# The first group's value projections moved ahead of the first q and gate, with 40 warm-up matmuls for 16

### What is the reference?

```python
proj = jnp.einsum('bsd,de->bse', x, w_in)
q, k, v, g = jnp.split(proj, 4, axis=-1)
...
    z = jnp.einsum('bhqd,bhkd->bhqk', qb, kb).astype(jnp.float32) * scale
    past = jnp.arange(q1)[None, :] < jnp.arange(q0, q1)[:, None]
    log_1mb = jnp.where(past, jax.nn.log_sigmoid(-z), 0.0)
    rev_cs = lax.cumsum(log_1mb, axis=log_1mb.ndim - 1, reverse=True)
    log_w = jax.nn.log_sigmoid(z) + rev_cs - log_1mb
    w = jnp.where(past, jnp.exp(log_w), 0.0)
    outs.append(jnp.einsum('bhqk,bhkd->bhqd', w.astype(v.dtype), vb))
...
y = jnp.einsum('bse,ed->bsd', o * jax.nn.silu(g), w_out)
return layer_norm(DEEPNORM_ALPHA * x + y, ln_g, ln_b)
```

### What was edited?

For the first group of two pairs the load of the value weights is issued before the last x tile (this core's own rows) and before the q and gate weights; their copies and subtractions are moved in the same way on ScalarE, VectorE and GpSimd. In `STEPS` the first three of the eight value projections of that group come before the first `qg`; the others, the splits and the transposes are laid out anew around them, and the group ends with the same last step. The warm-up has 40 matmuls.

```diff
-WARM_UP = 16
+WARM_UP = 40
...
-    steps = [("first", 0, 0), ("k_read", 0, 0), ("k_read", 0, 1), ("split_w", 2, K_), ("qg", 0, 0), ("qg", 0, 1),
-             ("v", 0, 0), ("turn_qg", 0, 0), ("split_w", 1, QG_), ("v", 0, 1), ("v_read", 0, 0), ("z", 0, 0),
-             ("z", 0, 1), ("v", 0, 2), ("z", 0, 2), ("k_read", 1, 0), ("k_read", 1, 1), ("v", 0, 3), ("v_read", 0, 1),
-             ("qg", 1, 0), ("qg", 1, 1), ("split_w", 2, QG_), ("v", 0, 4), ("turn_qg", 1, 0), ("v", 0, 5),
-             ("v_read", 0, 2), ("turn_w", 0, 0), ("v", 0, 6), ("turn_w", 0, 1), ("turn_w", 0, 2), ("v", 0, 7),
-             ("v_read", 0, 3), ("split_w", 1, V_)]
+    steps = [("first", 0, 0), ("k_read", 0, 0), ("k_read", 0, 1), ("split_w", 2, K_), ("v", 0, 0), ("v", 0, 1),
+             ("v_read", 0, 0), ("v", 0, 2), ("qg", 0, 0), ("qg", 0, 1), ("v", 0, 3), ("turn_qg", 0, 0),
+             ("v_read", 0, 1), ("split_w", 1, QG_), ("v", 0, 4), ("z", 0, 0), ("z", 0, 1), ("v", 0, 5), ("z", 0, 2),
+             ("k_read", 1, 0), ("k_read", 1, 1), ("v_read", 0, 2), ("qg", 1, 0), ("qg", 1, 1), ("split_w", 2, QG_),
+             ("v", 0, 6), ("turn_qg", 1, 0), ("turn_w", 0, 0), ("v", 0, 7), ("v_read", 0, 3), ("turn_w", 0, 1),
+             ("turn_w", 0, 2), ("split_w", 1, V_)]
...
-            for n in range(1, KT + 1):
+            for n in range(1, KT):
                 load_x(n)
                 if n in PIECE_AFTER:
                     for p in range(GROUP):
                         load_piece(p, PIECE_AFTER[n])
+            load_w(0, V_)
+            load_x(KT)
             load_w(0, QG_)
-            load_w(0, V_)
...
-            for n in range(1, KT + 1):
+            for n in range(1, KT):
                 x_high(n)
                 if n in PIECE_AFTER:
                     for p in range(GROUP):
                         piece_high(p, PIECE_AFTER[n])
+            w_high(0, V_)
+            x_high(KT)
             w_high(0, QG_)
-            w_high(0, V_)
...
-            for n in range(1, KT + 1):
+            for n in range(1, KT):
                 x_low(n)
+            w_tail_low(0, V_)
+            x_low(KT)
             w_tail_low(0, QG_)
-            w_tail_low(0, V_)
...
+            w_low(0, V_)
             w_low(0, QG_)
-            w_low(0, V_)
```

### What did one profiled run look like?

One profiled execution on the slowest core, in us unless ns is written; L12 is line 12 of the kernel. 1 busy time (PEld: TensorE's weight loads), 2 busy tenths in 40 slices (PEclk: granted clock), 3 DMA queues, 4 the chain that ended last, 5 costly groups with the idle time before them and its releaser, 6 DMA issues.

```text
span 294.7 us, 4276 instructions; the slowest of 8 cores (289.3 to 294.7 us)
## 1 busy us (share of the span) xinstructions
PE 269.6 (91%) x1708; PEld 244.2 (83%) x1708; DVE 158.2 (54%) x227; ACT 134.1 (46%) x240; POOL 104.5 (35%) x61
## 2 busy tenths in 40 slices
PE   4899499999999999999979999999989999998590
PEld 4788399999888999988859999888769999886380
DVE  0365234972559903225967705117958534468846
ACT  2663628554476435317516244319426154447120
POOL 1440564260954506172604114342605052353300
PEclk9799869999999999999979999999979999999697
DMA  5989680405123201200530103001960203200002
GB/s 117 288 306 257 217 274 13 142 1 216 48 98 142 73 0 41 103 0 2 214 142 3 71 2 142 0 2 22 290 260 2 71 13 131 71 3 1 0 2 71
DMA packets 7220, 28.40 MB, mean 96 GB/s; under 512 B 800, under 2 KB 1696, under 8 KB 5664
## 3 DMA queue, kind: packets, MB, share of 16 engines
q1 hardware_dynamic: 7200, 28.12, 29.5%
HBM read 27.59 MB, written 0.52 MB: 95 GB/s over the span
## 4 chain that ended last, share of the span: by engine, by line
PE 69%; DVE 9%; DMA 8%; issue 7%; ACT 4%; POOL 1%; SPq 0%; DVEq 0%; ACTq 0%
PE ps L438 30%; PE ps L381 18%; PE ps L462 7%; DMA x_raw<-in_xT 5%; DVE keep L815 5%; PE ps L538 5%; PE ps L499 3%; PE ps L515 3%; DMA w_raw<-in_w_qg 3%; PE ps L556 3%; ACT w_hi L597 1%; POOL w_lo L946 1%; DVE wt L837 1%; ACT x_hi L597 1%; ACT take L679 1%
## 5 line engine op out<-in xcount | busy, mean ns | idle before, releaser
L946 POOL TENSOR_TENSOR w_lo<-w_raw,w_hi 128x2048 fp32r<-128x2048 f32 (+2 forms) x18 | 63.3, 3518 | 96.4 <-ACT w_hi L597 96.3
L438 PE MATMUL ps<-w_hi,x_hi 128*128 128x256 f32 x256 | 73.4, 287 | 0.0
L438 PE MATMUL ps<-w_hi,x_lo 128*128 128x256 f32 x256 | 72.5, 283 | 0.0
L438 PE MATMUL ps<-w_lo,x_hi 128*128 128x256 f32 x256 | 72.5, 283 | 0.0
L438 PEld LDWEIGHTS ps<-w_lo,x_hi 128*128 128x128 f32 x256 | 49.3, 193 | 0.3
L438 PEld LDWEIGHTS ps<-w_hi,x_hi 128*128 128x128 f32 x256 | 49.3, 192 | 0.3
L438 PEld LDWEIGHTS ps<-w_hi,x_lo 128*128 128x128 f32 x256 | 49.1, 192 | 0.0
L381 PE MATMUL ps<-x_hi,w_hi 128*128 128x512 f32 x112 | 45.6, 417 | 3.4 <-ACT x_hi L597 3.4
L381 PE MATMUL ps<-x_hi,w_lo 128*128 128x512 f32 x112 | 44.3, 406 | 0.0
L381 PE MATMUL ps<-x_lo,w_hi 128*128 128x512 f32 x112 | 44.1, 405 | 0.0
L815 DVE TENSOR_TENSOR_SCAN keep<-keep,first 128x512 f32<-128x512 f32 (+1 forms) x24 | 37.3, 1554 | 4.5 <-ACT take L679 4.4
(11 more groups left out here) (99 smaller groups left out, 413.4 us busy)
## 6 DMA issues: line engine op xcount, KB each, us to landing
w_raw<-in_w_qg SPq DMA_DIRECT2D x8, 1024.0 KB, 5.0
w_raw<-in_w_v SPq DMA_DIRECT2D x4, 1024.0 KB, 6.2
w_raw<-in_w_out SPq DMA_DIRECT2D x8, 512.0 KB, 6.1
x_raw<-in_xT SPq DMA_DIRECT2D x7, 512.0 KB, 7.6
w_raw<-in_w_k SPq DMA_DIRECT2D x6, 512.0 KB, 5.0
x_raw<-in_xT SPq DMA_DIRECT2D x2, 256.0 KB, 6.5
x_raw<-in_xT_own SPq DMA_DIRECT2D x1, 512.0 KB, 5.9
x_raw<-in_ln_g SPq DMA_DIRECT2D x1, 512.0 KB, 7.6
```

The costliest lines, as they stand in the source:

```text
L438: mm = nc.tensor.matmul(ps[:, PROJ[kt // 2 % 2], at:at + V_COLS], x, w, start=(k == 0 and product == 0), stop=(k == KT - 1 and product == 2))
L946: nc.gpsimd.tensor_tensor(w_lo[:, cols], w_raw[:, cols], w_hi[:, cols].bitcast(F32), ALU.subtract).then_inc(w_split[part], 1)
```

### What were the times without the change?

| | |
|---|---|
| median of three runs | 298.43 us (297.68 to 298.76) |
| span of the profiled execution, slowest core (core 0) | 294.7 us |
| spans of the eight cores | 289.3 to 294.7 us |
| TensorE matmuls busy | 269.6 us, 91% of the span |
| VectorE, ScalarE, GpSimd busy | 158.2, 134.1, 104.5 us |
| 16 warm-up matmuls | from 1.22 us, 3.66 us long |
| first projection matmul | 8.25 us |
| granted TensorE clock from 8.20 to 11.00 us | 0.50 |
| granted TensorE clock from 11.00 to 20.00 us | 0.98 |

### Did it help?

Change in run time: +1.7%.

The changed kernel took 302.12 us (301.61 to 304.59, 4 runs) against 298.28 us before (4 runs): a ratio of 1.0168, 95% interval [1.0099, 1.0237]. The ratios in this document are estimates of their own and not quotients of two medians; here the medians give 1.013 (3.84 us), and elsewhere the two differ by 0.2% or less. It is slower by 1.3 to 1.7%, a little above the range that was forecast. The profiled execution is the longest of the four, 304.59 us, with a span of 302.8 us on its slowest core, core 3; the eight spans are 294.1 to 302.8 us.

A forecast was written before the change was run, and what follows sets the result against it. The prediction took the kernel, between first keys and first q and gate, as bound by the weights' loads and splits; +0.3 us at the start and 0.9 to 1.3 at the first turn gave 299.6 us, range 295.2 to 302.0.

The forecast's parts named there:

- this wait: First value products wait for the first keys' read, behind ScalarE's copy and VectorE's split of the q and gate weights.
- the start of the first value matmul: After the first keys on TensorE: forecast at 36.3 us, against 35.97 before, +0.3.
- the landing of the q and gate weights: Last of the three loads: put near 32.5 us, a queue gap earlier than the 34.02 of the last load before.
- the whole sum: Landing near 32.5 plus copy 1.91, VectorE's part 1.23 and key subtraction 0.68 gives 36.3 us for the first value matmul.
- +0.3, with the idle time and the low clock as before: At the first value matmul: start 36.3 against 35.97 us, with TensorE's 4.13 us idle and 0.50 clock unchanged.
- what they speed up there ends in the same wait: At the start: the added warm-ups fit in idle time, and their gain is lost in the wait before the value products.
- VectorE's part of the split: VectorE's share of splitting the q and gate weights, ahead of the first keys' subtraction: priced at 1.23 us.
- The waits further on: At the first turn: 10.4 us of matmuls against VectorE's 11.8 us, a new wait of about 1.3 us, at most partly hidden.
- +0.9 to 1.3: The new wait at the first turn as summed: about 1.3 us, at most partly hidden, so 0.9 to 1.3 us.

### Why was the prediction wrong?

**The main cause.** The value projections were brought forward, but the banks that they write into hold the first keys, and the read of those keys still stood in the queues of ScalarE and VectorE behind the q and gate weights, which the change made the last of three loads. With that read alone moved ahead of the copy of the q and gate weights the kernel took 295.84 us, 0.9942 [0.9907, 0.9977] of the time before, where the change took 1.0168 [1.0099, 1.0237] and, measured again, 1.0149 [1.0101, 1.0197]. So the loss is gone when this one wait is. Set against the change as measured, that is worth about 2% (1.0149 / 0.9942 = 1.021; each ratio is to the kernel before on its own chip); set against the change with 16 warm-ups, the nearest kernel on the same chip (299.23 us), it is 3.4 us.

**What was right.** The forecast named this wait, and its place. It put the start of the first value matmul at 36.3 us; the traces show 35.2 to 38.2 us, 36.54 on average. It put the landing of the q and gate weights near 32.5; their copy began at 30.7 to 33.7, at 32.0 on average. On six of the eight cores the whole sum holds, from a copy at 32.3 us to a restart at 36.2 on average; the other two are told below.

**The step that failed: "+0.3, with the idle time and the low clock as before".** The start was compared with one core, the slowest of the profiled execution, which restarted at 35.97 us after 4.13 us of idle time and then ran at a granted clock of 0.50. The other seven restarted at 33.0 to 36.1 us after 1.9 to 3.8 us, and only two more of them fell to 0.50. Over the eight cores the restart went from 35.18 to 36.54 us, +1.4, and the idle time from 2.90 to 5.14 us, and all eight cores now went on at 1.2 GHz. Summing one minus the granted clock over the slow stretch at the restart gives 0.81 us lost per core before and 2.05 us after, +1.24. With 30 useless matmuls in the idle time, seven of eight cores kept 2.4 GHz, and the kernel took only 1.0033 [0.9994, 1.0072] of the time before, though not on the chip of the changed kernel's repeat. The Trainium skill (TensorE: Matmul & The Clock Gate, What's actually happening) describes a gate between these two levels, set by how busy TensorE has recently been; the traces agree, with 0.50 on every core of the changed kernel after 4.1 to 6.1 us of idle time, and 1.00 kept on every core where the idle time was 0 to 1.6 us because the keys were read earlier.

**The warm-ups, "what they speed up there ends in the same wait".** It did end there, but the wait is idle time, and more of it can cost clock: the first keys end 0.9 us earlier (31.40 for 32.28 us on average). What is gained is clock at the start: before, the granted clock fell to 0.50 between 7.5 and 9.0 us on five of eight cores, behind the idle time after the 16 warm-ups; with 40 it fell there on no core of any trace. In the kernel before, 40 warm-ups for 16 made no difference (0.9995 [0.9965, 1.0025]) although the clock fell on all eight cores in the trace; a core's mean span rose by 0.6 us. A likely reason, not shown, is that the slowest core sets the time and that some cores were already that slow: three were in the trace before, whose chip is not on record. In the changed kernel 16 warm-ups gave 1.0058 [1.0021, 1.0095], against 1.0149 and 1.0168 with 40. As measured, the two parts together cost more than each alone. How much of that difference is the warm-ups' own stays open: the kernel with 16 and the repeat of the one with 40 ran on different chips, and on the second one the q and gate weights landed about 1 us later (their copy began at 32.7 us on average, against 31.7).

**A term that was missing: VectorE blocked by GpSimd.** The forecast priced VectorE's part of the split at 1.23 us. In the new order the own rows' subtraction starts while GpSimd splits the value weights, and takes 3.40 us: it begins at 30.76 on core 3 and ends at 34.16, 1.08 us after GpSimd's instruction of 29.66 to 33.08. VectorE then reaches its part of the q and gate split just after GpSimd has begun its own (34.08 and 33.98), and this one takes 3.37 us. On the two cores where that happened the value products started at 36.91 and 38.19 us, after the two longest idle times, 6.05 and 6.09 us. The Trainium skill (SBUF — State Buffer, Who interferes with whom) says that a VectorE instruction with two inputs in SBUF contends with a GpSimd instruction that reads SBUF, and that the one issued first holds the other up; the rows agree, since VectorE's part took 1.23 us where it began 0.04 us ahead of GpSimd (29.62 and 29.66) and 3.37 us where it began 0.10 us behind; GpSimd's own instruction took 3.42 us in the first case and 2.38 us in the second. By that order alone the read of the keys moves by 2.1 us. With the read of the keys moved ahead, none of this arose (1.2 to 1.3 us on every core, for the own rows and for VectorE's part), so that run takes away the wait and this delay together.

**The waits further on, forecast as 1.3 us at the first turn (the first transposing of the attention weights).** By the first turn TensorE had indeed waited 1.3 us, but 1.0 us of it earlier, for GpSimd's split of the second q and gate weights, and only 0.3 to 0.4 us for the keys at the turn itself. What was missed is a third wait, of 0.4 to 2.5 us, 1.2 on average, at the third turn. Its chain on core 3 of the changed kernel, in the order GpSimd, the queue of the loads (this line merges two loads; the first is issued at 64.00), ScalarE, VectorE, TensorE:

```profile
59.38 4.60 POOL L949 TENSOR_TENSOR w_lo<-w_raw,w_hi 128x2048 fp32r<-128x2048 f32 x1 [20.53 <-ACT w_hi L598]
...
64.00 13.70 SPq L321 DMA_DIRECT2D w_raw<-in_w_qg  x2
...
70.78 1.92 ACT L598 ACTIVATE w_hi<-w_raw 128x2048 fp32r<-128x2048 f32 x1 [3.19 <-DMA w_raw<-in_w_qg]
...
75.34 0.68 DVE L839 TENSOR_TENSOR wt<-ps,wt 128x512 fp32r<-128x512 f32 x1
...
76.17 0.63 PE L516 MATMUL ps<-ident,take 128*128 128x128 f32 x4 [1.60 <-DVE wt L839]
```

The second q and gate weights are split later, at 59.38 to 63.98; only then can the third pair's be loaded into their place (64.00, landing at 70.76); ScalarE stands 3.19 us at that copy, with the second pair's q behind it; VectorE's next parts come late, and the turn with them. This order of steps alone, with the loads and the warm-ups of before, took 1.0043 [1.0011, 1.0074] of the time before; there the third wait stood on only two cores of eight (0.8 and 0.9 us). So it does not come of the order alone, and what else sets it stays open.

**The sum.** Up to the first key matmul of the third pair the eight cores went from 68.9 to 74.1 us on average, +5.15: +1.36 of later restart, +2.26 of waits after it, +1.24 of clock, and 0.3 that was not placed. The forecast had +0.3, +0.9 to 1.3, and nothing. The slowest core alone, core 0 before and core 3 after, went from 71.3 to 76.6 us, +5.3: +2.2 of later restart (VectorE's blocked subtraction alone is 2.1), +2.9 of waits, -0.5 of clock, since it had lost 3.1 us of clock before too, and 0.7 not placed. The clock is thus a cost that spread to the other cores; how much of the measured 3.84 us it makes is not shown. Behind that place the mean span grew by another 1.6 us and the lost clock by 1.8 us, for a cause that stays open. These are two single executions, the changed kernel's the longest of its four.

### What carries over to other kernels?

Bringing work forward helps only if everything that it waits for comes forward too: list the reads that free its output banks, and where these stand in the queues of the other engines. Read the place of a change on every core, not on the slowest alone; a cost that one core already pays can spread to all. And a time saved ahead of a fixed wait is idle time, which on TensorE can take the clock down as well.

### What did the runs show of the hardware that was not expected?

The first warm-ups run at little more than half the later speed although the granted clock reads 1.00 there. On core 3 of the changed kernel, with matmuls of one size throughout:

```profile
1.20:5.00 3.80, 3.78 (x17) 3.78 (x18) 0.24 (x1) 1.02 (x2) 0.00 (x0) 1.00 0.57 53
5.00:8.20 3.20, 3.20 (x25) 3.05 (x23) 0.00 (x0) 0.89 (x2) 0.73 (x1) 1.00 0.90 280
```

The first take 3.78 / 17 = 0.22 us each, the later ones 3.20 / 25 = 0.13 us. So the column says nothing of the clock at the very start.

Equal idle times did not have equal effects. In the kernel before the clock stayed up after 2.80 us of idle time on one core; in the changed kernel with 16 warm-ups it fell after 2.79 us on another, and with useless matmuls in the idle time of the changed kernel it fell on one core after only 1.95 us. What tells these cores apart was not tried.
